# First expert's gated product ahead of a weight split in the first expert block, and Silu's table load moved behind the last Exp

### Which function is being tuned?

```python
grp = jnp.argmax(g_logits, axis=-1)                 # one group of 8 experts for each token
p_grp = ...                                         # softmax weight of that group
top_val, top_idx = lax.top_k(e_logits, TOP_K)       # two experts of the group
comb = jax.nn.softmax(top_val, axis=-1) * p_grp
...
h = jax.nn.silu(xb @ w1[e]) * (xb @ w3[e])          # xb: tokens of expert e
y += comb * (h @ w2[e])
```

### What does the change do?

In block 0 alone, VectorE does the step of unit 1 (expert 0's `hw`) ahead of the split of unit 4 in place of behind it. ScalarE does a Silu on a scratch column directly after the routing's last Exp, with a result that nobody reads. The rest of `in_step` and all other blocks keep their order.

```diff
-        def in_step(split, units, n0, r, prepared, prepare, at_step):
+        def in_step(split, units, n0, r, prepared, prepare, at_step, first=None):
 
             done = AHEAD if prepared else 0
             for i, u in enumerate(units):
                 upto = min(i + AHEAD + 1, len(units) + (AHEAD if prepare else 0))
+                if i == first:
+                    at_step(n0 + i, u)
                 for k in range(done, upto):
                     split(n0 + k, r)
                 done = max(done, upto)
-                at_step(n0 + i, u)
+                if i != first:
+                    at_step(n0 + i, u)
...
                 nc.scalar.activation(wd[1][:, :], wd[0][:, :], ACT.Exp).then_inc(S["texp_done"], 1)
+                nc.scalar.activation(rs2[:, 0, :], rs2[:, 1, :], ACT.Silu)
                 rows_hi(0, 1)
...
-                    in_step(lo_unit, units, n0, r, prepared, prepare, step)
+                    in_step(lo_unit, units, n0, r, prepared, prepare, step, 1 if isinstance(b, int) and b == 0 else None)
```

### What does the profiler show before the change?

The page is one execution under the profiler, slowest core; times in us unless marked ns, Lnnn a source line. Parts: engine busy times, 40 slices in busy tenths (PEclk is TensorE's granted clock), DMA queues, the critical chain, the costliest instruction groups (busy, mean ns, idle before and its releaser), DMA issues.

```text
span 1967.0 us, 27018 instructions
## 1 busy us (share of the span) xinstructions
PE 1922.5 (98%) x9252; PEld 1574.9 (80%) x9252; DVE 1423.3 (72%) x1818; ACT 1207.3 (61%) x1516; POOL 154.6 (8%) x169
## 2 busy tenths in 40 slices
PE   9999999999999999999999999999999999999997
PEld 7977777878888888888789777778788888888886
DVE  5454443678989899889834544445798998998897
ACT  5454443447777777777644554343577777777775
POOL 1000000130110011010000000001200110110000
PEclk9999999999999999999999999999999999999999
DMA  5221184479999999999621211734999999999992
GB/s 176 64 65 43 43 216 135 182 282 389 385 370 369 381 384 366 378 389 371 217 75 51 65 62 57 220 102 179 338 379 385 384 366 379 386 368 369 382 381 106
DMA packets 158792, 503.54 MB, mean 256 GB/s; under 512 B 22411, under 2 KB 38795, under 8 KB 158705
## 3 DMA queue, kind: packets, MB, share of 16 engines
q1 hardware_dynamic: 146192, 459.70, 63.3%
q0 software_dynamic: 12512, 42.69, 7.0%
HBM read 490.18 MB, written 32.79 MB: 266 GB/s over the span
## 4 chain that ended last, share of the span: by engine, by line
PE 93%; DVE 4%; ACT 1%; issue 1%; DMA 0%; DVEq 0%; SPq 0%; ACTq 0%
PE ps L1586 27%; PE ps L1588 26%; PE ps L1587 26%; PE ps L1823 3%; PE ps L1754 2%; PE ps L1759 2%; PE ps L1809 2%; PE ps L1953 1%; DVE wl L1079 1%; PE ps L1914 1%; PE ps L1868 1%; PE ps L1926 1%; PE ps L1633 1%; DVE gb L1345 1%; DVE ml L1134 0%
## 5 line engine op out<-in xcount | busy, mean ns | idle before, releaser
L1079 DVE TENSOR_TENSOR wl<-raw,wh 128x2048 fp32r<-128x2048 f32 (+1 forms) x402 | 908.2, 2278 | 167.1 <-ACT wh L701 164.4
L701 ACT ACTIVATE wh<-raw 128x2048 fp32r<-128x2048 f32 (+1 forms) x406 | 754.1, 1883 | 67.0 <-PE ps L1588 66.5
L1586 PE MATMUL ps<-wh,xgh 128*128 128x512 f32 x1024 | 414.6, 405 | 0.0
L1588 PE MATMUL ps<-wh,xgl 128*128 128x512 f32 x1024 | 403.4, 394 | 0.0
L1587 PE MATMUL ps<-wl,xgh 128*128 128x512 f32 x1024 | 400.9, 392 | 0.0
L1588 PEld LDWEIGHTS ps<-wh,xgl 128*128 128x128 f32 x1024 | 192.6, 188 | 43.7
L1587 PEld LDWEIGHTS ps<-wl,xgh 128*128 128x128 f32 x1024 | 193.3, 189 | 38.3
L1586 PEld LDWEIGHTS ps<-wh,xgh 128*128 128x128 f32 x1024 | 192.6, 188 | 37.7 <-issue 0.2
L1586 PE MATMUL ps<-wh,hth 128*128 128x512 f32 x512 | 200.7, 392 | 2.0 <-DVE htl L1134 2.0
L1588 PE MATMUL ps<-wh,htl 128*128 128x512 f32 x512 | 201.0, 393 | 0.0
L1587 PE MATMUL ps<-wl,hth 128*128 128x512 f32 x512 | 200.4, 391 | 0.0
(11 more groups left out here) (309 smaller groups left out, 2614.1 us busy)
## 6 DMA issues: line engine op xcount, KB each, us to landing
raw<-in_w SPq DMA_DIRECT2D x512, 512.0 KB, 6.1
raw<-in_w SPq DMA_DIRECT2D x128, 1024.0 KB
raw<-in_w_gate SPq DMA_DIRECT2D x16, 1024.0 KB
xslots<-zrow POOLq DMA_DIRECT2D x2, 6240.0 KB, 35.8
raw<-in_w_out SPq DMA_DIRECT2D x8, 1024.0 KB
xg<-xslots POOLq DMA_DIRECT2D x14, 520.0 KB, 7.2
raw<-in_w_in SPq DMA_DIRECT2D x8, 800.0 KB
raw<-in_w_oa SPq DMA_DIRECT2D x4, 1024.0 KB
```

Source lines behind the costliest of these rows:

```text
L701: return nc.scalar.activation(dst, src, ACT.Copy)
L1079: return V.tensor_tensor(dst, src, hi.bitcast(F32), ALU.subtract)
L1586: MM(dst, lh, rh, start=first, stop=False)
L1588: return MM(dst, ll, rh, start=False, stop=last)
```

### How fast was the old version?

| | before |
|---|---|
| median of 3 runs | 1968.23 us (1967.73 to 1970.68) |
| profiled execution, its own time | 1968.86 us |
| its span | 1967.0 us |
| TensorE (PE) busy | 1922.5 us, 98% of the span |
| VectorE (DVE) busy | 1423.3 us, 72% |
| ScalarE (ACT) busy | 1207.3 us, 61% |
| mean granted TensorE clock | 0.994 of full speed |

### Faster or slower?

The edit hardly moved the run time (-0.27%).

| | before | after |
|---|---|---|
| median | 1968.32 us (8 runs, 1967.16 to 1970.68) | 1962.55 us (8 runs, 1961.42 to 1966.44) |
| ratio after to before | | 0.9973, 95% interval 0.9964 to 0.9982 |
| span of the profiled execution | 1967.0 us | 1962.4 us |
| mean granted clock of that execution | 0.994 | 0.993 |

The ratio stands for 5.3 us less, with an interval of 3.5 to 7.1 us (0.0018 and 0.0036 of 1968); the two medians lie 5.8 us apart.

The account below looks back on a forecast made before the run. TensorE was taken to bound the kernel, held up by VectorE once per layer in block 0. The sum was 1968.23 - 4.5 (waiting) - 1.0 (clock) = 1962.7 us, range 1960.7 to 1965.2 us.

Parts of the forecast that it names:

- The shift of hw by one split: Block 0, both layers: hw and TensorE's transposes start 2.24 us earlier, 4.5 us in all; some 0.5 us idle stays.
- Unit 4, whose split hw overtakes, is still split in time: Block 0: split ends at about 427.6 us, TensorE wants it at about 428.5 us, so no new wait.
- Later blocks give nothing back: Blocks after block 0: TensorE paces them, so the gain of 4.5 us should last to the end.
- The strongest way to no gain: Block 0: splits, rounded units or weight transfers lack lead, TensorE waits instead, leaving 1968 us; chance of within 0.2%: 0.21.
- The early table load neither helps nor costs: ScalarE behind the last Exp: load of 1.28 us fits 2.88 us idle; Silu comes earlier, but VectorE is busy until 424.86 us.
- The clock term: Behind the first layer's gap: clock of 0.62 loses 1.7 us; a shorter gap may avoid it, counted as 1.0 us.

### Why was the prediction right?

The main cause of the measured gain is the order on VectorE. Before, it split two units of weights (each 128x2048, 4.48 us for both) and only then made hw, expert 0's gated product, for which TensorE stood idle 2.74 us and 2.76 us, once per layer. With hw ahead of the second split TensorE's transposes of hw start 2.2 us earlier in both layers: 9.92 us instead of 12.12 and 12.14 us behind the block's first up matmul. That is 4.4 us of the 5.3 us (3.5 to 7.1) that the ratio of 0.9973 gives. With this order alone, without the early table load, the kernel took 1962.14 us, the same ratio.

The forecast was 1962.7 us, the median measured is 1962.55 us. That they lie 0.2 us apart is in part luck: the eight runs spread from 1961.42 to 1966.44 us, and the forecast's smaller term, 1.0 us of clock, is not settled in its size. Without it the sum would be 1963.7 us, which the interval of the ratio, 1961.2 to 1964.8 us, holds as well. Point by point:

- **The shift of hw by one split, 2 x 2.24 = 4.5 us, with some 0.5 us of idle time left.** Measured 2.20 and 2.22 us, with 0.54 and 0.53 us left. Putting hw one split further back instead moved the transposes by 2.2 us the other way, in both layers. Here each split ahead of hw costs TensorE the length of a split.
- **Unit 4, whose split hw overtakes, is still split in time.** It was to be ready at about 427.6 us and wanted by TensorE at about 428.5 us, in the times of the trace before. After, two splits start at 424.58 us and take 2.24 us each, so the first ends at about 426.8 us, and TensorE's first matmul of unit 4 starts at 427.78 us. As the block began 0.63 us earlier in this trace, these are 427.4 and 428.4 us in the times of the trace before. TensorE had no wait there.
- **Later blocks give nothing back.** From block 1 to block 7 of the first layer TensorE's lead over the trace before stays at 4.4 us (2.2 us from the order, 1.56 us of clock, 0.63 us from ahead of the block), and TensorE waits for nothing between 440 and 960 us in either trace. The strongest way to no gain, that splits or transfers had too little lead, did not come about.
- **The early table load neither helps nor costs.** With the order alone the kernel took 1962.14 us, ratio 0.9973 (0.9964 to 0.9983), the same ratio as with both parts; with the table load alone it took 1967.05 us, ratio 1.0 (0.9991 to 1.0009), and TensorE still stood idle 2.72 and 2.75 us. Even with the late load, Silu ended 0.27 us before VectorE could start hw.
- **The clock term, 1.0 us, tied to the first layer's gap and a loss of 1.7 us there.** This is the step that was attributed wrongly, and its size is not settled. A dip of TensorE's granted clock costs 1.55 us (10.15 against 8.60 us for the same work, from expert 0's to expert 1's transposes), and it is tied to no layer: with the table load alone, and thus the same gaps, it came in the second layer and not in the first. Of these four gaps of 2.7 us, two had a dip. Taken as a rate, an estimate from four gaps, that would be 2 x 1.55 / 2 = 1.55 us per execution, rather than 1.0 us. Of the four gaps of half a microsecond (the whole change, and the order alone) none had one.

How much of the 5.3 us is clock is not settled by the times. Waiting alone, 4.4 us, and waiting with one dip, 6.0 us (what the traces give from block 0's first up matmul to expert 1's transposes, both layers together), both lie within 3.5 to 7.1 us. With TensorE's gap of before filled by idle matmuls, whose result nobody reads, the trace has no dip behind it, but the time, 1968.12 us, ratio 0.9997 (0.9988 to 1.0006), cannot tell a gain of 1.6 us from none. That the clock behind a gap does reach the end is shown for a longer one: with hw put behind one split more than before, the gap was 4.9 us, the clock behind it 0.50, and the kernel took 1976.95 us, 7.9 us (5.1 to 10.6) more than the kernel before; with hw just as late, and idle matmuls in that gap, it took 1970.71 us, 2.8 us (1.0 to 4.5) more.

Taken together, four runs give an estimate. None of the whole change, the order alone, the filled gap of before and the filled longer gap has a dip behind its gaps in its trace. Their times against the kernel before are -5.3, -5.3, -0.6 and +2.8 us, of which waiting, by the traces, is -4.4, -4.4, 0.0 and +4.4 us. What is left is 0.9, 0.9, 0.6 and 1.6 us, on average 1.0 us, that the kernel before would lose to its clock there. Each of the four alone is uncertain by some 1.8 us, and two of them share their runs of the kernel before, so the size of the forecast's term is plausible but not shown.

The two profiled spans differ by 4.6 us, though the traces differ by 6.0 us in this stretch and by 0.6 us ahead of it. The granted clock also dips at other places, not alike in every execution. Between the two layers the trace after lost more at two of them, as the busy time by stretch shows, first before, then after (the granted clock is the third column from the right):

```profile
960.00:1000.00 40.00, 33.44 (x173) 28.07 (x172) 24.42 (x45) 21.21 (x40) 0.00 (x0) 0.96 0.32 116
...
1255.00:1285.00 30.00, 27.24 (x141) 21.49 (x140) 12.03 (x21) 12.64 (x22) 3.47 (x4) 0.94 0.77 238
```

```profile
960.00:1000.00 40.00, 33.47 (x169) 28.31 (x169) 23.66 (x52) 22.18 (x45) 0.00 (x0) 0.91 0.32 116
...
1255.00:1285.00 30.00, 27.60 (x131) 22.19 (x130) 10.78 (x17) 12.90 (x19) 3.46 (x4) 0.89 0.72 205
```

From expert 1's transposes in the first layer (437.70 us before, 433.31 us after) to the first up matmul of block 0 in the second (1393.60 and 1390.90 us) the trace after took 957.59 us against 955.90 us, 1.7 us more. Of the change only the second layer's early table load lies there, and the trace with that load alone took 956.05 us. A last 0.3 us was given back behind expert 1's transposes of the second layer (4.92 us ahead there, 4.6 us at the end), where TensorE's waits come to 1.2 us after and 1.0 us before. So the 6.6 us become 4.6 us.

### What carries over to other kernels?

Where one engine does prefetch work and, in the same queue, a short step that another engine waits for, put the step ahead of as much prefetch as the lead allows, at the place where the trace shows the wait, here the first block alone. The gain is the length of the prefetch item that it overtakes (2.2 us here), at most the wait itself (2.7 us here), and so long as that item still arrives in time. Check the second half of such a change against the wait that ends last: here Silu was ready ahead of VectorE with or without the early table load. Price an idle gap of TensorE as its length and, apart from that, the clock that may be lost behind it. Compare a place across several traces before putting a single dip into a sum.

### What did the runs show of the hardware?

- TensorE's granted clock behind an idle gap: of four gaps of 2.7 us two were followed by a dip that cost 1.55 us, of four gaps of 0.5 to 0.6 us none, of four gaps filled with idle matmuls (0.3 to 0.4 us idle left) none. In the kernel before the dip came late: behind the first layer's gap, which ends at 427.55 us, matmuls start every 0.23 us at first, and every 0.43 us only from 428.6 to 431.6 us. Both gaps of 4.9 us in the one trace that has them were followed by 0.50 of the clock from the first matmul on, at a cost of 2.8 and 2.5 us. These are counts of few gaps, not rates.
- 0.50 of full speed is the 1.2 GHz level of the two, 1.00 the 2.4 GHz level. The Trainium skill, page "TensorE: Matmul & The Clock Gate", section "What's actually happening", says that the clock is gated by how busy TensorE has recently been, and falls to half when it is idle. The traces agree: behind the gap of 4.9 us the clock was 0.50, and with matmuls whose result nobody reads in that gap it was 1.00.
- A switch of ScalarE's table from Exp to Silu, with the engine otherwise free, took 1.28 us: Exp ended at 412.20 us, the load ran from 412.22 us, and the dummy Silu started at 413.51 us. The Trainium skill, page "ScalarE: Activation LUTs", section "What ACT_TABLE_LOAD costs", gives 1283 ns for the load, which agrees, and about 2.66 us for every switch to another set, with a drain of about 1380 ns. Here the measurement differs, and it decides: from the end of Exp to the start of Silu were 1.31 us, load included.
